# A hybrid decoder layer on eight cores: merging instruction streams by a cost model in place of by proportion

**Profile.** The page is one execution under the profiler, slowest core; times in us unless marked ns, Lnnn a source line. Parts: engine busy times, 40 slices in busy tenths (PEclk is TensorE's granted clock), DMA queues, the critical chain, the costliest instruction groups (busy, mean ns, idle before and its releaser), DMA issues.

```text
span 2880.9 us, 29478 instructions; the slowest of 8 cores (2874.9 to 2880.9 us)
## 1 busy us (share of the span) xinstructions
PE 1422.7 (49%) x9554; PEld 867.8 (30%) x9635; DVE 792.1 (27%) x1798; ACT 718.8 (25%) x1505; POOL 357.1 (12%) x462
## 2 busy tenths in 40 slices
PE   0245455445454444233016555554420869796964
PEld 0123343333333333111004444433210334343423
DVE  0144444544444442432001222223110112121110
ACT  0133333332333332111003444434210111212110
POOL 0100100010100011111110111110111121212121
PEclk9976677767677776555558777779565989898985
DMA  8300000000000000122430000017654515151516
GB/s 204 54 1 1 1 1 1 1 1 1 1 1 1 1 1 10 47 65 73 74 58 30 1 1 1 1 71 243 188 83 61 71 44 66 44 66 41 69 40 75
DMA packets 109565, 128.97 MB, mean 45 GB/s; under 512 B 14323, under 2 KB 83971, under 8 KB 109414
## 3 DMA queue, kind: packets, MB, share of 16 engines
q0 software_dynamic: 70512, 63.51, 15.1%
q1 hardware_dynamic: 38902, 63.57, 6.8%
HBM read 166.63 MB, written 17.64 MB: 64 GB/s over the span
## 4 chain that ended last, share of the span: by engine, by line
PE 35%; DVE 19%; DMA 18%; issue 12%; ACT 8%; POOL 6%; DVEq 1%; ACTq 0%; POOLq 0%; SPq 0%
PE bank L384 31%; DVE R L366 8%; DVE R L372 8%; ACT R L363 5%; POOL R L366 3%; DMA R<-w_down 3%; PE bank L387 3%; DMA R<-w_in 3%; ACT R L376 3%; DMA R<-w_up 3%; DVE R L369 2%; POOL h L366 2%; DMA R<-w_gate 2%; DMA R<-cv 1%; PE bank L382 1%
## 5 line engine op out<-in xcount | busy, mean ns | idle before, releaser
L384 PE MATMUL bank<-R 128*128 128x512 bf16 (+7 forms) x7466 | 1211.5, 319 | 456.1 <-DVE R L372 167.6
L384 PEld LDWEIGHTS bank<-R 128*128 128x128 bf16 (+3 forms) x7547 | 651.3, 111 | 899.9 <-issue 579.0
L387 PE MATMUL bank<-identb,R 128*128 128x128 bf16 (+2 forms) x1288 | 228.2, 262 | 654.2 <-ACT R L363 520.1
L363 ACT ACTIVATE R<-bank 128x512 f32<-128x512 f32 (+6 forms) x383 | 188.3, 496 | 872.7 <-PE bank L384 754.5
L366 DVE TENSOR_TENSOR R<-bank,R 128x512 bf16<-128x512 f32 (+5 forms) x326 | 191.3, 591 | 573.4 <-PE bank L384 520.2
L387 PEld LDWEIGHTS bank<-identb,R 128*128 128x128 bf16 (+2 forms) x1288 | 129.6, 120 | 727.8 <-issue 706.0
L366 POOL TENSOR_TENSOR R<-R,cst 128x1 f32<-128x1 f32 (+4 forms) x138 | 88.0, 637 | 1464.3 <-DVE R L369 1464.2
L376 ACT COPY R<-bank 128x512 f32<-128x512 f32 (+7 forms) x244 | 154.4, 634 | 361.0 <-PE bank L387 218.2
L384 PE MATMUL bank<-cst,R 128*128 128x128 f32 (+2 forms) x348 | 111.0, 448 | 174.3 <-DVE R L366 116.9
L366 DVE TENSOR_TENSOR R<-bank,gcol 128x1024 bf16<-128x1024 bf16 (+1 forms) x53 | 63.2, 1192 | 477.3 <-PE bank L387 351.4
L366 DVE TENSOR_TENSOR R<-R 128x512 f32<-128x512 f32 (+9 forms) x251 | 107.8, 438 | 299.0 <-ACT R L363 270.0
(11 more groups left out here) (53 smaller groups left out, 467.3 us busy)
## 6 DMA issues: line engine op xcount, KB each, us to landing
R<-w_up POOLq DMA_DIRECT2D x55, 512.0 KB, 6.4
R<-ck SPq DMA_DIRECT2D x16, 1024.0 KB, 5.7
R<-cv SPq DMA_DIRECT2D x16, 1024.0 KB, 7.7
h<-x_p SPq DMA_DIRECT2D x16, 512.0 KB, 25.1
y_p<-h SPq DMA_DIRECT2D x16, 512.0 KB, 2.6
R<-w_in POOLq DMA_DIRECT2D x8, 774.0 KB, 10.5
R<-w_gate POOLq DMA_DIRECT2D x8, 704.0 KB, 6.3
R<-w_down POOLq DMA_DIRECT2D x22, 256.0 KB, 3.8
```

The lines of the kernel that those rows point to most:

```text
L363: kb.op("act", lambda e: e.activation(**kw), R_, W_)
L384: kb.op("pe", lambda e: e.matmul(out, lhsT=lhsT, rhs=rhs, start=start, stop=stop), R_, W_)
L387: kb.op("pe", lambda e: e.transpose(out=out, in_=in_, identity=ident), R_, W_)
```

**Starting point.**

| what | before |
|---|---|
| time, median of 3 (lowest to highest) | 2888.45 us (2885.54 to 2941.6) |
| the profiled execution's own time | 2882.42 us |
| its span, slowest core (all cores 2874.9 to 2880.9) | 2880.9 us |
| PE / PEld busy | 1422.7 us (49%) / 867.8 us (30%) |
| DVE / ACT / POOL busy | 792.1 us (27%) / 718.8 us (25%) / 357.1 us (12%) |
| chain that ended last, by engine | PE 35%, DVE 19%, DMA 18%, issue 12%, ACT 8%, POOL 6% |
| mean granted TensorE clock | 0.746 of full speed |

**Reference program.**

```python
def decoder_layer(x, s_gla, s_ssm, conv_buf, mk, mv, lw):
    m, s_gla, s_ssm, conv_buf = mixer(rmsnorm(x, lw['ln_mix_pre']), s_gla, s_ssm, conv_buf, lw)
    h = x + rmsnorm(m, lw['ln_mix_post'])
    a = cross_attend(rmsnorm(h, lw['ln_xa_pre']), mk, mv, lw['w_xq'], lw['w_xo'])
    h = h + rmsnorm(a, lw['ln_xa_post'])
    hf = rmsnorm(h, lw['ln_ffn_pre'])
    f = (jax.nn.silu(hf @ lw['w_gate']) * (hf @ lw['w_up'])) @ lw['w_down']
    h = h + rmsnorm(f, lw['ln_ffn_post'])
    return h, s_gla, s_ssm, conv_buf
```

**Patch.** The fraction rule is replaced by a list scheduler. Each record gets a cost in us, worked out from its output size (or, for a matmul, from its moving operand). `Sched` keeps for each engine the time at which it is free and for each buffer the end of the last write and read. `merge` takes again and again the stream whose next record could start first; a tie goes to the stream with more cost left. The state is kept from one merge to the next. Records marked as glue stay with the one before them, as they did.

```diff
-def interleave(*lists):
-...
-                f = (pos[i] + 0.5) / len(l)
-                if bf is None or f < bf:
-                    best, bf = i, f
-...
+class Sched:
+    LAT = 0.3
+...
+    def _ready(self, rec):
+        kind, eng, fn, R_, W_, glue, cost = rec
+        t = self.eng_free.get(eng, 0.0)
+        for b in R_:
+            t = max(t, self.bw.get(id(b), 0.0) + self.LAT)
+            if b.psum:
+                t = max(t, self.br.get(id(b), 0.0) + self.LAT)
+        for b in W_:
+            t = max(t, self.bw.get(id(b), 0.0) + self.LAT, self.br.get(id(b), 0.0) + self.LAT)
+        return t
+
+    def _commit(self, rec):
+        kind, eng, fn, R_, W_, glue, cost = rec
+        st_ = self._ready(rec)
+        if kind == "dma":
+            self.eng_free[eng] = st_ + 0.6
+            fin = st_ + cost
+        else:
+            fin = st_ + cost
+            self.eng_free[eng] = fin
+        for b in R_:
+            if self.br.get(id(b), 0.0) < fin:
+                self.br[id(b)] = fin
+        for b in W_:
+            self.bw[id(b)] = fin
+            self.br[id(b)] = 0.0
+
+    def merge(self, *lists):
+        lists = [l for l in lists if l]
+        pos = [0] * len(lists)
+        rem = [sum(r[6] for r in l) for l in lists]
+...
+            for i, l in enumerate(lists):
+                if pos[i] < len(l):
+                    t = self._ready(l[pos[i]])
+                    if bt is None or t < bt - 1e-9 or (abs(t - bt) <= 1e-9 and rem[i] > rem[best]):
+                        best, bt = i, t
+            while True:
+                rec = lists[best][pos[best]]
+                self._commit(rec)
+                out.append(rec)
+                rem[best] -= rec[6]
+                pos[best] += 1
+                if not (pos[best] < len(lists[best]) and lists[best][pos[best]][5]):
+                    break
+        return out
...
     def act(R_, W_, **kw):
-        kb.op("act", lambda e: e.activation(**kw), R_, W_)
+        kb.op("act", lambda e: e.activation(**kw), R_, W_, cost=0.2 + _n(kw["out"]) / 1400.0)
...
     def mm(R_, W_, out, lhsT, rhs, start=True, stop=True, skip=False):
+        n = _n(rhs) * (4 if lhsT.dtype == F32 else 1)
+        c = 0.03 + n / 2400.0
...
```

More of the change, by code:

```diff
@@ L100, in replay @@
     def replay(self, recs):
-        for kind, eng, fn, R_, W_, _g in recs:
+        for kind, eng, fn, R_, W_, _g, _c in recs:
             if kind == "op":
@@ L105, in replay, with op @@
                 self.dma(eng, fn, R_, W_)
-    def op(self, eng, fn, reads=(), writes=()):
+    def op(self, eng, fn, reads=(), writes=(), cost=0.3):
         if self.rec is not None:
-            self.rec.append(("op", eng, fn, tuple(reads), tuple(writes), self.glue))
+            self.rec.append(("op", eng, fn, tuple(reads), tuple(writes), self.glue, cost))
             return
@@ L120, in op, with dma @@
         return idx
-    def dma(self, eng, fn, reads=(), writes=()):
+    def dma(self, eng, fn, reads=(), writes=(), cost=2.5):
         if self.rec is not None:
-            self.rec.append(("dma", eng, fn, tuple(reads), tuple(writes), False))
+            self.rec.append(("dma", eng, fn, tuple(reads), tuple(writes), False, cost))
             return
@@ L231, in emit, with __init__ @@
         es.close()
-def interleave(*lists):
[L235 to L242, removed]
-                f = (pos[i] + 0.5) / len(l)
-                if bf is None or f < bf:
-                    best, bf = i, f
[L246 to L251, removed]
+class Sched:
+    LAT = 0.3
+    def __init__(self):
+        self.eng_free = {}
+        self.bw = {}
+        self.br = {}
+    def _ready(self, rec):
[27 more added lines that the diff above has]
+        rem = [sum(r[6] for r in l) for l in lists]
+        out = []
+        total = sum(len(l) for l in lists)
+        while len(out) < total:
+            best, bt = None, None
+            for i, l in enumerate(lists):
[12 more added lines that the diff above has]
+        return out
@@ L287, in build_program, with interleave @@
     kb = KB(nc)
+    sched = Sched()
+    def interleave(*lists):
+        return sched.merge(*lists)
     h_t = kb.sb("h", [128, NT + 1, D], F32)
@@ L360, in bc, with _n @@
         return ap.unsqueeze(len(ap.shape)).to_broadcast(list(shape))
+    def _n(ap):
+        n = 1
+        for d in ap.shape[1:]:
+            n *= d
+        return n
     def act(R_, W_, **kw):
-        kb.op("act", lambda e: e.activation(**kw), R_, W_)
+        kb.op("act", lambda e: e.activation(**kw), R_, W_, cost=0.2 + _n(kw["out"]) / 1400.0)
     def tt(eng, R_, W_, **kw):
-        kb.op(eng, lambda e: e.tensor_tensor(**kw), R_, W_)
+        c = (0.1 + _n(kw["out"]) / 900.0) if eng == "dve" else (0.25 + _n(kw["out"]) / 500.0)
+        kb.op(eng, lambda e: e.tensor_tensor(**kw), R_, W_, cost=c)
@@ L368, in ts @@
     def ts(eng, R_, W_, **kw):
-        kb.op(eng, lambda e: e.tensor_scalar(**kw), R_, W_)
+        c = (0.1 + _n(kw["out"]) / 900.0) if eng == "dve" else (0.25 + _n(kw["out"]) / 500.0)
+        kb.op(eng, lambda e: e.tensor_scalar(**kw), R_, W_, cost=c)
     def stt(R_, W_, **kw):
-        kb.op("dve", lambda e: e.scalar_tensor_tensor(**kw), R_, W_)
+        kb.op("dve", lambda e: e.scalar_tensor_tensor(**kw), R_, W_, cost=0.1 + _n(kw["out"]) / 900.0)
     def cp(eng, R_, W_, out, in_):
         if eng == "act":
-            kb.op("act", lambda e: e.copy(out=out, in_=in_), R_, W_)
+            kb.op("act", lambda e: e.copy(out=out, in_=in_), R_, W_, cost=0.2 + _n(out) / 1400.0)
@@ L377, in cp @@
         else:
-            kb.op(eng, lambda e: e.tensor_copy(out=out, in_=in_), R_, W_)
+            kb.op(eng, lambda e: e.tensor_copy(out=out, in_=in_), R_, W_, cost=0.1 + _n(out) / 900.0)
     def mm(R_, W_, out, lhsT, rhs, start=True, stop=True, skip=False):
+        n = _n(rhs) * (4 if lhsT.dtype == F32 else 1)
+        c = 0.03 + n / 2400.0
         if skip:
-            kb.op("pe", lambda e: e.matmul(out, lhsT=lhsT, rhs=rhs, start=start, stop=stop, skip_group_check=True), R_, W_)
+            kb.op("pe", lambda e: e.matmul(out, lhsT=lhsT, rhs=rhs, start=start, stop=stop, skip_group_check=True), R_, W_, cost=c)
@@ L383, in mm @@
         else:
-            kb.op("pe", lambda e: e.matmul(out, lhsT=lhsT, rhs=rhs, start=start, stop=stop), R_, W_)
+            kb.op("pe", lambda e: e.matmul(out, lhsT=lhsT, rhs=rhs, start=start, stop=stop), R_, W_, cost=c)
     def tr(R_, W_, out, in_, ident):
-        kb.op("pe", lambda e: e.transpose(out=out, in_=in_, identity=ident), R_, W_)
+        kb.op("pe", lambda e: e.transpose(out=out, in_=in_, identity=ident), R_, W_, cost=0.1 * (4 if in_.dtype == F32 else 1))
     def ld(eng, W_, out, in_, R_=(), slow=False):
```

**Forecast.** The prediction took chains between engines and waits in in-order queues, not engine time, as the bound. Savings of 60, 48 and 5 us, about 113 off 2888, gave 2775 us, 8 times in 10 between 2690 and 2880.

**After the run.** New time over old: 1.0525, so slower.

The kernel with the list scheduler took 3052.34 us (median of 10 runs, 3041.58 to 3124.9) against 2917.31 us (10 runs, 2885.54 to 2946.76) for the kernel before. The ratio of the times is 1.0525, 95% interval 1.047 to 1.058. The profiled execution took 3049.67 us, its span is 3048.1 us.

What follows compares the result with a forecast made beforehand.

Steps and rivals of the forecast that it cites:

- The rival: Mixer, from the experiments: TensorE's transposes and output projection alternating with gate products make the tile long; no chance given.
- The step that failed: Mixer's middle and tail: both streams keep their relative order, convolution after gate products and beside output projection; no size given.
- The way to the other side: Mixer: post-norm products land inside VectorE's convolution, ScalarE changes tables more; 6 us for 15 tiles, 2978 us; slower chance 0.11.
- The start of the tile: Mixer: gate exponential goes before the norm's scaling copy on ScalarE; about 4 us for each of 15 overlapped tiles, 60 us.
- Cross-attention: Cross-attention iterations: scores, values and softmax go first while the norm waits; 3 us less, 16 times, 48 us.
- The feed-forward: Feed-forward part: few norms to move, so 5 us less.
- The clock: TensorE's granted clock, 0.72 in the mixer and 0.79 in cross-attention, may rise a little; no time given.

**Why the prediction was wrong.**

**The main cause.** The prediction said 2775 us, faster; the kernel took 3052 us, 5.25% more. In each of the 15 merges of the mixer the list scheduler put the 32 convolution operations behind the post-norm's sum in VectorE's in-order queue. VectorE then sat idle in front of that sum (11.2 to 12.6 us a tile, 11.9 in the mean), waiting for the output projection, where the convolution had run before. A tile went from 61.4 to 73.2 us (mean distance of GpSimd's additions to h over 13 tiles) and the prompt part of the mixer took 176 us more. With the post-norm alone put back behind the convolution, all else as after, the tile took 62.6 us and the kernel 2896.1 us. With the convolution (and the four operations recorded behind it) put behind the post-norm in the kernel before, it took 3083.2 us, 198 more than 2885.0. So the cause is shown both ways. The rival, that TensorE's new order makes the tile long, is refuted as the main cause, but it is real in a small part: with the post-norm put back, VectorE still waits 3.6 us a tile in front of the convolution, about 2 of them for TensorE's order.

**The step that failed.** The prediction saw that the cost model adds 0.3 us to each matmul of an accumulation (it counts 0.38 us with 128 columns and 0.54 us with 512, where the prediction had about 0.4 for all), and that both streams become chains of about 80 us in the model (one merge takes 83.7). From there it said, without working it out, that their middle and tail would "stand to each other much as now", with the convolution behind the gate products and beside the output projection. That step failed. Under the old rule the last gate product was queued ahead of the output projection. In the model's own clock, for one merge, the output projection's matmuls start at 708.89 to 717.22, the post-norm's sum at 718.63, the last gate product at 720.24 and the first convolution operation at 720.78. The convolution can't be chosen before that gate product, as the scheduler sees only the head of each stream, so none of it came beside the output projection. It wasn't a near-tie between two operations: the convolution is 17 us long in the model and starts 2.2 us behind the sum. On the chip the prompt part of the mixer grew by 176 us. With the charge dropped between TensorE's own writes, and nothing else changed, the convolution starts ahead of the last products into `mix`, and the kernel took 2692.7 us, 6.6% less than the kernel before.

**The way to the other side was named, and priced at half.** The prediction had "the two post-norm products land inside the 32 convolution operations", at 6 us a tile with nothing gained elsewhere. The sum, the scaling and the first product landed in front of all 32, the second product in front of all but one (in the last merge in front of all), so the whole convolution waited, not a part; and the tile lost 11.8 us, net of what its start gained. It also said that ScalarE would change tables more often; the mixer's prompt part has 33 table loads in both kernels.

**The start of the tile.** Forecast: the gate exponential passes the norm's scaling copy, about 4 us a tile, 60 us in all. The order came as forecast, and the exponential follows its input from VectorE by 2.1 us (667.94 to 670.06) instead of 5.6. From the convolution's end to the two exponentials behind it on ScalarE the time fell from 11.3 us (699.25 to 710.54) to 6.0 us (667.60 to 673.63). But it brought nothing in the end. With the post-norm put back the tile took 62.6 us, still 1.2 more than before. There the stretch from the convolution's end to VectorE's next product of the scan is 9.7 us (647.07 to 656.75) instead of 12.9 (699.25 to 712.18), 3.2 us won, and to the end of the last products into `mix` it is 44.9 us (647.07 to 691.98) instead of 47.7 (637.05 to 684.79). But VectorE then waits 3.6 us in front of the convolution, where before it waited for nothing. What a tile wins at its head it loses again at its tail: the forecast had no term for what the new order does to the operations in front of the convolution. That wait wasn't taken out by itself.

**Cross-attention.** Forecast 3 us of 23.8 for each iteration, 48 us; measured 3.4 us (23.9 to 20.5 us over 13 iterations) and 44.8 us for the part. The size was right, and the order came as forecast: matmuls of scores and values run while the norm waits, where TensorE had been idle for 4.69 us. This was read from the traces and not tried by itself; the granted clock rose from 0.79 to 0.83 in the same stretch, and how much of the gain is the clock's stays open.

**The feed-forward.** Forecast 5 us less, measured 32.5 us more, so this term had the wrong sign. The two traces show TensorE waiting longer for the loads of the up weights. From the end of the first group on (2365 us before, 2500 us after), TensorE's waits for them were:

```profile
PE bank L384 <- DMA R<-w_up: 56.3, 14, 17.8
```

```profile
PE bank L437 <- DMA R<-w_up: 85.4, 14, 16.3
```

That is 29 us more; the other waits of TensorE in that stretch are 6 us less. In both kernels the next group's first two loads stand on GpSimd's queue behind the last addition to h. All four norms now stand ahead, between the matmuls of the first tile's down projection; from its first matmul to the second tile's it is 22.5 us (2441.7 to 2464.2) instead of 13.1 (2306.1 to 2319.2), and of that the later tiles give back a part. The first up matmul follows the issue of its load by 10.2 us (2508.9 to 2519.1) instead of 6.9 (2366.9 to 2373.8). Order isn't all of it: with the old rule back in the mixer alone, the feed-forward's lists are the same as in the kernel after, yet the part took 831.8 us and not 843.3, with 76.5 us of these waits and not 85.4. Why the load takes longer stays open; nothing in the feed-forward was tried by itself.

**The clock.** It was forecast to rise a little. It did in cross-attention, from 0.79 to 0.83. It fell in the mixer, from 0.72 to 0.66, and TensorE's busy share fell with it, from 49.5% to 44.5%. With the post-norm put back behind the convolution it was 0.67, and the time was almost that of before, so the clock is not what cost the 176 us.

**What to carry to other kernels.**

Before any sum, read from the merged order itself (a print of it) which long block of work stands behind which wait on each in-order queue. Here a block of 32 operations that was ready stood behind one that waited for another engine, and putting only the waiting operations behind it gave back 152 of the 176 us. In a cost model, charge a latency between engines and not between operations that really follow each other on one engine: the 0.3 us between TensorE's own writes made its streams look slower than they are, and without it the same scheduler went from 3052 to 2693 us. A scheduler that sees only the head of each stream can't start a ready block that was recorded behind unready work, so the order in which a stream is recorded is part of the schedule; recording it in another order was not tried here.

**What the runs showed of the hardware.**

VectorE's convolution operations became long where they met GpSimd's addition to h. The chain of the kernel after (start us, us, what), and GpSimd's queue at the same time:

```profile
650.82 0.35 DVE R L423
651.26 2.34 DVE R L423
653.70 1.17 DVE R L423
...
655.42 0.36 DVE R L423
```

```profile
651.11 2.34 POOL L416 TENSOR_TENSOR h<-h,R 128x1024 f32<-128x1024 f32 x1 [2.05 <-DVE R L423]
653.40 1.31 POOL L416 TENSOR_TENSOR R<-R 128x512 f32<-128x512 f32 x1
```

A 128x128 operation that takes 0.36 us otherwise took 2.34 and then 1.17 us, and each ended within 0.2 us of the end of one of GpSimd's operations. The Trainium skill, page "SBUF — State Buffer", section "Who interferes with whom", says that a VectorE instruction with two inputs in SBUF and a GpSimd instruction that reads SBUF contend for a port pair that is an exclusive lock. The trace agrees: these operations have two SBUF inputs, the first long one started at 651.26, just behind GpSimd's addition (651.11), and it ended just behind it. On the page the whole group is

```profile
L423 DVE SCALAR_TENSOR_TENSOR R<-R 128x128 f32<-128x128 f32 (+3 forms) x459 | 204.1, 445 | 112.2 <-ACT R L412 52.7
```

and with the post-norm put back behind the convolution, where the addition meets other work,

```profile
L423 DVE SCALAR_TENSOR_TENSOR R<-R 128x128 f32<-128x128 f32 (+3 forms) x459 | 166.1, 362 | 114.4 <-ACT R L412 51.7
```

38 us of busy time, 2.5 us a tile, come from that meeting: a second price of the queue position, beside the idle time of 11.9 us in the mean.

Matmuls of one accumulation do follow each other closely. In cross-attention the chain of the kernel after has 32 of them (four accumulations of eight), 128 columns each, in 1.96 us, 61 ns each, where the cost model charged 383 ns:

```profile
1731.26 1.96 PE bank L437 x32
```
